# A hybrid decoder block on one core: w_out in two passes over the token tiles, an expert load moved between them, and expert rows summed in DRAM by accumulating scatters

**Trace summary.** How to read it: one execution, slowest core, us unless ns; L and a number is a source line. 1 busy time by engine, 2 the same in 40 slices (tenths; PEclk the granted TensorE clock), 3 DMA queues, 4 the chain that set the end, 5 groups by cost and what they waited for, 6 DMA issues and landing times.

```text
span 1598.8 us, 18306 instructions
## 1 busy us (share of the span) xinstructions
PE 1403.5 (88%) x7838; PEld 810.2 (51%) x7838; DVE 491.7 (31%) x918; ACT 187.8 (12%) x368; POOL 239.5 (15%) x236
## 2 busy tenths in 40 slices
PE   8999999999999999999878778877877777777786
PEld 7888544555554456555444344444444444444442
DVE  2799977445322135311111110111111111111114
ACT  3004214222210011000000000000000000000001
POOL 1003803533220000111101101110110111111000
PEclk9999999999999999999999999999999999999999
DMA  7224221111118408999999999999999999999974
GB/s 221 73 86 159 74 84 53 53 53 53 53 53 293 188 31 361 408 424 424 424 426 423 425 424 426 426 424 426 424 424 425 425 424 426 425 426 425 425 307 183
DMA packets 72449, 467.97 MB, mean 293 GB/s; under 512 B 15004, under 2 KB 23512, under 8 KB 48303
## 3 DMA queue, kind: packets, MB, share of 16 engines
q1 hardware_dynamic: 62351, 456.38, 69.4%
q0 software_dynamic: 10000, 10.40, 1.9%
q10 hardware_dynamic: 16, 0.00, 0.0%
HBM read 466.33 MB, written 24.64 MB: 307 GB/s over the span
## 4 chain that ended last, share of the span: by engine, by line
PE 50%; DMA 47%; DVE 2%; issue 1%; ACT 0%; POOLq 0%; POOL 0%; SPq 0%; DVEq 0%; ACTq 0%
DMA arena<-w_ed 20%; PE PS L637 16%; DMA arena<-w_eg 15%; DMA arena<-w_eu 12%; PE PS L561 8%; PE PS L855 7%; PE PS L762 3%; PE PS L654 3%; PE PS L870 3%; PE PS L698 2%; PE PS L536 1%; PE PS L951 0%; PE PS L955 0%; PE PS L720 0%; PE PS L577 0%
## 5 line engine op out<-in xcount | busy, mean ns | idle before, releaser
L855 PE MATMUL PS<-arena 128*64 128x256 f32 x4096 | 496.5, 393 | 101.9 <-DMA arena<-w_eg 80.3
L855 PEld LDWEIGHTS PS<-arena 128*64 128x64 f32 x4096 | 302.9, 135 | 296.9 <-issue 130.9
L870 PE MATMUL PS<-arena 128*64 128x512 f32 x1024 | 233.3, 596 | 63.7 <-DMA arena<-w_ed 63.7
L637 PE MATMUL PS<-arena 128*128 128x512 f32 x576 | 251.4, 593 | 0.7 <-ACT arena L1002 0.7
L1800 DVE COPY arena<-PS 128x256 f32<-128x256 f32 x64 | 27.2, 425 | 536.9 <-PE PS L864 536.7
L870 PEld LDWEIGHTS PS<-arena 128*64 128x64 f32 x1024 | 79.6, 136 | 189.6 <-issue 186.7
L637 PEld LDWEIGHTS PS<-arena 128*128 128x128 f32 x576 | 108.0, 190 | 128.4 <-issue 127.1
L1417 DVE SCALAR_TENSOR_TENSOR arena<-arena 128x512 f32<-128x512 f32 x240 | 167.1, 773 | 0.0
L1277 POOL DMA_INDIRECT y_rows<-arena,to_rows x62 | 62.1, 1002 | 681.5 <-ACT arena L1141 672.7
L561 PE MATMUL PS<-arena 128*128 128x264 f32 x608 | 136.3, 386 | 0.0
L561 PEld LDWEIGHTS PS<-arena 128*128 128x128 f32 x608 | 115.4, 190 | 20.1 <-issue 0.4
(11 more groups left out here) (227 smaller groups left out, 834.1 us busy)
## 6 DMA issues: line engine op xcount, KB each, us to landing
arena<-w_eg SPq DMA_DIRECT2D x64, 2048.0 KB, 47.5
arena<-w_eu SPq DMA_DIRECT2D x64, 2048.0 KB, 46.8
arena<-w_ed SPq DMA_DIRECT2D x64, 2048.0 KB, 47.1
arena<-w_in SPq DMA_DIRECT2D x10, 2048.0 KB, 7.8
arena<-w_in SPq DMA_DIRECT2D x8, 1024.0 KB, 9.5
y_rows<-arena SPq DMA_DIRECT2D x8, 512.0 KB, 12.0
arena<-w_pw SPq DMA_DIRECT2D x2, 2048.0 KB, 7.8
arena<-w_out SPq DMA_DIRECT2D x2, 2048.0 KB, 16.4
```

What stands on the lines that cost most here:

```text
L637: t = pe.matmul(PS[:, b, :], w[:, k, P * c:P * c + P], moving[:, k, 0:T], start=(k == 0), stop=(k == KT - 1))
L855: t = pe.matmul(PS[CAP * g:CAP * g + CAP, bank, 256 * a:256 * a + 256], xv[:, k, col0:col0 + CAP], w[:, k, g], start=(k == 0), stop=(k == ...
L870: t = pe.matmul(PS[CAP * g:CAP * g + CAP, 6 + e, :], hT[e][:, j % 2, j // 2, :], w[:, j, 512 * g:512 * g + 512], start=(j == 0), stop=(j = ...
```

**Timings so far.**

| what | value |
|---|---|
| time, median of 3 | 1602.29 us (1600.33 to 1602.43) |
| the profiled execution's own time | 1600.63 us |
| its span in the trace | 1598.8 us |
| TensorE busy | 1403.5 us (88%) |
| VectorE, ScalarE, GpSimd busy | 491.7, 187.8, 239.5 us |
| DMA | 467.97 MB, mean 293 GB/s |
| chain that ended last | PE 50%, DMA 47%, DVE 2%, issue 1% |

**Computes.**

```python
h = h + (g_a * branch_a + g_b * branch_b) @ w_out[i]      # 1024 x 1024
hn2 = rmsnorm(h, norm2_g[i]).reshape(B * L, D_MODEL)
y = hier_moe(hn2, ...)                                    # below
h = h + y.reshape(B, L, D_MODEL)
return rmsnorm(h, final_norm_g)[:, N_META:, :]

# hier_moe
g_w, g_idx = lax.top_k(softmax(xf @ w_rg + b_rg), 1)      # one group of 8
top_p, top_i = lax.top_k(softmax(logits of the group's 8 experts), 2)
weights = g_w * top_p / sum(top_p)
expert_id = g_idx * 8 + top_i
...
yb = (silu(xblk @ w_gate[e]) * (xblk @ w_up[e])) @ w_down[e]   # each 1024 x 512 or 512 x 1024
y = einsum('tk,tkd->td', weights, y_slot)
```

**Change tried.** It has two parts. First, w_out is run in two passes: column half 0 of all four tiles, then column half 1. Transposes and logits are split into halves too, so that the first half of each tile's transpose follows the first pass. The first ring chunk of w_out is thereby free after the first pass, and the expert load number 6 is issued on it instead of after the whole projection. Second, the buffer of expert rows has one row per token instead of two: each row's routing weight is multiplied in on VectorE when the expert's hidden vector is made (the 0.5 of SwiGLU becomes a per-row weight), and the scatter adds to DRAM instead of overwriting it. Each scatter now waits until the scatter of the expert before it has landed. The index matmul has 128 columns instead of 66, the clearing and the reading back have half the bytes, and the diagonal matmuls are gone. The blocks for overflowing experts change in the same way.

```diff
-        y_d = nc.dram_tensor("y_rows", (2 * T * 2, 512), FP).ap()
+        y_d = nc.dram_tensor("y_rows", (T * 2, 512), FP).ap()
...
-        AB = view(MID + D + 512, 8 * (NE + 2))
+        AB = view(SC, 8 * 2 * NE)
...
# SyncE
-                    for a in range(8):
+                    for a in range(NT):
                         sp.dma_start(y_clear[a], view(QE, D)).then_inc(sem("y_cleared"), 16)
...
             expert_load(5)
+            used(sp, len(chunks) - 2)
+            expert_load(6)
             used(sp, len(chunks) - 1)
-            expert_load(6)
             expert_load(7)
             expert_load(8)
...
             for i in range(NT):
-                for k in range(2):
-                    sp.dma_start(yt[2 * i + k], y_of[k, i]).then_inc(sem(f"y_back{i}"), 16)
+                sp.dma_start(yt[i], y_of[i]).then_inc(sem(f"y_back{i}"), 16)
...
# TensorE
+            def out_part(i, j, a):
+                w = chunk_ready(C_OUT + j)
+                if a == 0:
+                    out_bank[0] = next_single()
+                for k in range(4 * a, 4 * a + 4):
+                    t = pe.matmul(PS[:, out_bank[0], :], GT[:, k, P * i:P * i + P], w[:, k, :], start=(k == 0), stop=(k == KT - 1))
+                if a:
+                    t.then_inc(sem("single_done"), 1)
...
             out_half(0, 0)
+            out_half(1, 0)
+            turn_h2(0, 0)
+            out_half(2, 0)
+            turn_h2(1, 0)
+            out_half(3, 0)
+            turn_h2(2, 0)
             out_half(0, 1)
-            out_half(1, 0)
-            turn_h2(0)
-            out_half(1, 1)
-            logits(0)
-            out_half(2, 0)
-            turn_h2(1)
-            out_half(2, 1)
-            logits(1)
-            out_half(3, 0)
-            turn_h2(2)
+            turn_h2(3, 0)
+            out_part(1, 1, 0)
+            turn_h2(0, 1)
+            out_part(1, 1, 1)
+            logits(0, 0)
+            logits(0, 1)
+            out_part(2, 1, 0)
+            turn_h2(1, 1)
+            out_part(2, 1, 1)
+            logits(1, 0)
+            logits(1, 1)
+            out_part(3, 1, 0)
+            turn_h2(2, 1)
+            out_part(3, 1, 1)
+            logits(2, 0)
+            logits(2, 1)
+            logits(3, 0)
+            turn_h2(3, 1)
             ranks(0)
-            out_half(3, 1)
-            turn_h2(3)
-            logits(2)
-            logits(3)
+            logits(3, 1)
...
-                    slots_by_row(6, OR, AB, NE + 2).then_inc(sem("idx_done"), 1)
+                    slots_by_row(6, OR, AB, 2 * NE).then_inc(sem("idx_done"), 1)
...
                     for g in range(2):
-                        pe.matmul(PS[:, 2 * i + g, :], spread[e]..., ysb[e]..., start=(e == 0), stop=False)
-                pe.wait_ge(sem(f"y_back{i}"), 32)
-                for g in range(2):
-                    t = pe.matmul(PS[:, 2 * i + g, :], diag_w[:, i, :], yt[2 * i + 1][:, 512 * g:512 * g + 512], start=False, stop=True)
+                        t = pe.matmul(PS[:, 2 * i + g, :], spread[e]..., ysb[e]..., start=(e == 0), stop=(e == 1))
...
# GpSimd
                 pool.wait_ge(sem(f"y_taken{e}"), n // 2 + 1)
+                if n:
+                    pool.wait_ge(sem(f"y_stored{1 - e}"), 16 * ((n - 1) // 2 + 1))
                 pool.nop().then_inc(sem("dma_index"), 1)
                 pool.indirect_dma_start(y_d, bass.IndirectOffsetOnAxis(ap=to_rows[:, n:n + 1], axis=0), ysb[e], None,
-                                        bounds_check=4 * T - 1, oob_is_err=False).then_inc(sem(f"y_stored{e}"), 16)
+                                        bounds_check=2 * T - 1, oob_is_err=False, compute_op=ALU.add).then_inc(sem(f"y_stored{e}"), 16)
...
+            pool.wait_ge(sem("idx_done"), 1)
             link(pool.memset(xg, 0.0))
...
# VectorE: order of the routing
             add_half(0, 0)
+            add_half(1, 0)
+            take_hT(0, 0)
+            add_half(2, 0)
+            take_hT(1, 0)
+            add_half(3, 0)
+            take_hT(2, 0)
             add_half(0, 1)
             finish_h(0)
-            add_half(1, 0)
-            take_hT(0)
+            take_hT(3, 0)
+            take_hT(0, 1)
             rms(0, NT + 2)
             add_half(1, 1)
             finish_h(1)
             take_logits(0)
-            add_half(2, 0)
-            take_hT(1)
+            take_hT(1, 1)
             rms(1, NT + 3)
             add_half(2, 1)
             finish_h(2)
             take_logits(1)
+            take_hT(2, 1)
             route(0)
-            add_half(3, 0)
-            take_hT(2)
             rms(2, NT + 4)
-            first_onehots(0)
             add_half(3, 1)
             finish_h(3)
-            take_hT(3)
             take_logits(2)
+            take_hT(3, 1)
+            first_onehots(0)
             rms(3, NT + 5)
             take_logits(3)
             route(1)
...
-            tt(ab3[:, :, NE:NE + 2], A8[:, :, NE - 2:NE], each(view(PRM, 8), 2), ALU.mult)
+            tt(ab3[:, :, NE:2 * NE], A8, each(view(PRM, 8), NE), ALU.mult)
...
-                dve.scalar_tensor_tensor(out=hid[e], in0=hid[e], scalar=0.5, in1=ps[:, 256:512], op0=ALU.mult,
+                dve.scalar_tensor_tensor(out=hid[e], in0=hid[e], scalar=weight, in1=ps[:, 256:512], op0=ALU.mult,
                                          op1=ALU.mult).then_inc(sem("h_ready" + s), 1)
...
-            half_swiglu(0, 0, "0")
             dve.wait_ge(sem("idx_done"), 1)
-            s0, inv, tok = indices(6, NE)
+            half_weights(w_tab, 6, NE)
+            half_swiglu(0, 0, "0", weight_of(0))
+            tok = indices(6, NE)
...
             def add_first(i):
-                dve.wait_ge(sem(f"y_back{i}"), 32)
-                dve.scalar_tensor_tensor(out=xr[:, i, :], in0=yt[2 * i], scalar=wgt[0][:, i:i + 1], in1=xr[:, i, :],
-                                         op0=ALU.mult, op1=ALU.add).then_inc(sem("first_added"), 1)
+                dve.wait_ge(sem(f"y_back{i}"), 16)
+                dve.tensor_tensor(xr[:, i, :], xr[:, i, :], yt[i], ALU.add).then_inc(sem("first_added"), 1)
```

More of the change, by code:

```diff
@@ L201, in program @@
         MID = BF + 8192
-        hT_r = [view(MID + D * i, D, "p (k t) -> p k t", k=KT) for i in range(2)]
+        hT_low = [view(MID + 512 * i, 512, "p (k t) -> p k t", k=4) for i in range(NT)]
+        hT_high = [view(TH + 512 * i, 512, "p (k t) -> p k t", k=4) for i in range(2)]
+        hT_r0 = view(MID, D, "p (k t) -> p k t", k=KT)
         assert MID + 2 * D + 16 <= SC
@@ L216, in arr @@
             return view(at, n, pattern, **kw)
-        squares = view(TH, D)
         oh = arr(32, "p (i g) -> p i g", i=NT)
@@ L254, in program @@
         OR = view(MID + D, 512)
-        AB = view(MID + D + 512, 8 * (NE + 2))
-        OR_over, AB_over = view(MID + 1536, 512), view(MID + 768, 128)
+        AB = view(SC, 8 * 2 * NE)
+        OR_over, AB_over = view(MID + 1536, 512), view(MID + 768, 256)
+        w_tab = view(MEAN, NE)
+        w_over = view(MEAN + NE, 16)
+        w_now = view(MEAN + NE + 16, 1)
         ends = view(MID + D, 16 * NE, "p (b e) -> p b e", b=16)
@@ L281, in program @@
         ysb = [view(MID + D + 512 * i, 512) for i in range(2)]
-        C_SLOT, Y_SLOTS, F_SLOT, OVER_SLOTS = 182 % NSLOTS, (183 % NSLOTS, 184 % NSLOTS), 185 % NSLOTS, (190 % NSLOTS, 191 % NSLOTS, 189 % NSLOTS)
+        C_SLOT, Y_SLOT, F_SLOT, OVER_SLOTS = 182 % NSLOTS, 183 % NSLOTS, 185 % NSLOTS, (190 % NSLOTS, 191 % NSLOTS, 189 % NSLOTS)
         spread = [wslot[C_SLOT][:, 512 * e:512 * e + 512] for e in range(2)]
-        diag_w = wslot[C_SLOT][:, 1024:1536].rearrange("p (i t) -> p i t", i=NT)
         token_no = wslot[C_SLOT][:, 1536:2048]
         fgb = wslot[C_SLOT][:, 2048:3072]
-        yt = [wslot[Y_SLOTS[i // 4]][:, D * (i % 4):D * (i % 4) + D] for i in range(8)]
+        yt = [wslot[Y_SLOT][:, D * i:D * i + D] for i in range(NT)]
         fin = [wslot[F_SLOT][:, D * i:D * i + D] for i in range(NT)]
@@ L290, in program @@
         last_tok = view(PRM + 280, 2)
-        last_w = view(PRM + 282, 2)
         win_c = w_in.rearrange("(k p) c -> p k c", p=P)
@@ L506, in _ @@
                 sp.nop()
-            sp.wait_ge(sem("weights_used"), 185)
+            sp.wait_ge(sem("weights_used"), 184)
             sp.wait_ge(sem("y_stored0"), 16 * (NE // 2 - 1))
             sp.wait_ge(sem("y_stored1"), 16 * (NE // 2 - 1))
-            y_of = y_d.rearrange("(k i p g) c -> k i p (g c)", k=2, i=NT, g=2)
+            y_of = y_d.rearrange("(i p g) c -> i p (g c)", i=NT, g=2)
             for i in range(NT):
-                for k in range(2):
-                    sp.dma_start(yt[2 * i + k], y_of[k, i]).then_inc(sem(f"y_back{i}"), 16)
+                sp.dma_start(yt[i], y_of[i]).then_inc(sem(f"y_back{i}"), 16)
                 if i == 0:
@@ L757, in _ @@
             pe.wait_ge(sem("mix_ready"), 8)
-            def out_half(i, j):
[L759 to L787, removed]
+            out_bank = [0]
@@ new lines, in out_part @@
```

(118 more changed lines are left out.)

**Effect.** Slower: a run takes 0.9% more time than it did.

| | time, median | ratio to before, 95% interval | span of the profiled execution |
|---|---|---|---|
| before | 1602.36 us | | 1598.8 us |
| after | 1615.93 us (1615.2 to 1616.63) | 1.009 (1.0078 to 1.0102) | 1614.4 us |

What follows compares the result with a forecast made beforehand. From about 657 us the expert weight stream (DMA at 424 to 426 GB/s) was taken as the bound. Routing +5, shorter end -4 and scatter reads +4 gave +5, from 1602.3 to 1607 us, range 1597 to 1619.

Steps and rivals of the forecast that it cites:

- The accumulating scatters read about 4 MB more; at 425 GB/s at most 10 us; I take 4.: Expert weight stream: extra reads of the accumulating scatters lengthen it by 4 us, at most about 10 on a full DMA.
- Waiting for the previous scatter costs nothing.: Scatters between experts: one lands in about 8 us and an expert takes 15, so the wait costs nothing.
- The early load buys nothing.: Load 6, ahead of routing: loads 6 to 8 finish by about 618 us, next issue 621.05; earlier issue only lengthens the gap.
- The routing path gets about 5 us longer.: Routing before the unbroken stream: last logits 2.4 us later, index matmuls +1.6, SwiGLU, weight table and wider one-hots +1.1; about +5.
- The end gets 4 us shorter.: Kernel end: diagonal matmuls leave TensorE, about -3 us after VectorE becomes the bound, and -1 for halved read-back bytes.

**Why the prediction was right in direction, and where its terms missed.**

It forecast 1607 us (+5) in a range of 1597 to 1619, slower as the likeliest outcome; measured were 1615.93 us (+13.6). The main cause of the loss is the adding itself: with the same scatters and the same waits but plain writes, the stream of expert weights was 909.4 us long, as in the kernel before (909.3), against 923.7 us with adding, and the kernel took 1604.61 us instead of 1615.93. The direction was forecast with its reasons; that the time still lies in the range owes more to the width of the range, as the largest term came out above its own stated maximum.

- **"The accumulating scatters read about 4 MB more; at 425 GB/s at most 10 us; I take 4."** This term was mis-sized, and its upper bound was wrong: it measured 14.4 us. The bound priced the reading of the rows at the rate of the weight loads, spread evenly over the DMA engines. Neither holds. With every row skipped and the scatters and their waits kept, the stream was 895.0 us long, so the 4.13 MB of added rows cost 28.7 us. Their packets alone took about 21 us on each of the 16 engines (2.7% of the span against 1.4%), where plain writes of the rows took about 8 us (1.9% against 1.4%). The engines also finish less evenly: in the 40 us before the last weights land, the DMA share was 0.80 with the rows skipped, 0.67 with plain writes and in the kernel before, and 0.50 with adding, and the last landing waits for the slowest engine. Which engines lag, and why, the traces do not show.
- **"Waiting for the previous scatter costs nothing."** Right for the time, though not because every scatter has landed by then. With adding, a scatter landed after 11.1 us in the median instead of 8.2 us, and GpSimd did wait for one before 10 of the 62 (91.4 us in all, at most 11.4), although an expert takes about 15 us on average. With all rows skipped it also waited ten times (87.3 us), and that stream was the shortest of all, 895.0 us; the DMA engines were full in both (share 1.01 from 700 to 1500 us), so the scatters held back left none without work. The Trainium skill, "DMA: Bandwidth & Descriptors", section "Rules for kernel authors", says that an accumulating DMA reads its destination and writes it later, so that another DMA's write that lands in between is lost, and that the earlier DMA's semaphore has to be waited for. By that rule these waits are needed; no run here took them away.
- **"The early load buys nothing."** Right within the noise. With the two passes and the early load alone, load 6 was issued at 569 us instead of 602 us, the stream kept its 909.4 us, and the kernel took 1603.92 us against 1601.07 us before on that chip. With the load alone put back in the changed kernel the stream was 923.6 us and the kernel took 1617.17 us; the 1.2 us more stand ahead of the stream, where a store of token rows took 11.3 us behind three loads instead of 9.7 us behind two. DMA had nothing else to do in that gap; it could only have helped if the next issue had waited for loads 6 to 8, and it waits for the routing.
- **"The routing path gets about 5 us longer."** Right in kind, too small: 7.9 us. The last logits came 2.7 us later (610.24 instead of 607.56; the forecast was 2.4), behind the choice for the first two tiles on VectorE. The index matmuls added 1.4 us (the forecast 1.6) and the weight table with the first SwiGLU 1.0 us (1.1). What was not in the sum: a wait of 1.9 us of VectorE for the store of tile 2's rows, and 0.9 us for the third expert's gate product (6.34 us instead of 5.44). The store is where the two parts of the change meet. The second part puts the one-hot table into the buffer that the store reads. The first part makes the store late: 608.11 instead of 598.00 us, behind the loads issued at about 603 us, where it lands after 9.7 us; in the kernel before, the three stores issued ahead of those loads landed after 3.0 us in the median, and the fourth, behind them, after 10.5 us. With the accumulating rows alone, w_out in its old order, there was no such wait. With the choice for the first two tiles moved ahead of tile 2's transpose copy, and the last normalisation ahead of the first one-hots, the logits were back at 607.36 us and yet the unbroken stream began only 1.4 us earlier, because the store then took 11.5 us; the kernel took 1614.92 us. The Trainium skill, "DMA: Bandwidth & Descriptors", section "SWDGE vs HWDGE vs iDMA", says that each DMA engine takes turns between the queues of the two kinds of issue; by that, a store from GpSimd shares the engines with SyncE's loads in flight, and these traces agree (3.0 us on idle engines, 9.7 to 11.5 us behind loads).
- **"The end gets 4 us shorter."** The mechanism was right, and from the last landing to the last residual add it measured -3.7 us (20.0 to 16.3 us): VectorE took over as the bound once the diagonal matmuls had left TensorE. Another 3.0 us came where the prediction had nothing: from the issue of the last output store to the end of the execution it is 6.9 us before and 3.9 us after. It goes with the adding (6.9 us with plain writes); the cause stays open.

Summed up in the spans of the two traces: +7.9 (routing) +14.4 (adding) -3.7 (shorter end) -3.0 (close) = +15.6 us; in the medians 13.6 us. The direction of each of its terms was read rightly; the sum, +5 against +13.6, missed by 8.6 us, mostly by the price of an added row (14.4 against 4).

**What to carry to other kernels.**

- Before a plain scatter is turned into an accumulating one in a kernel whose DMA is full, do not price the rows by their bytes at the rate of large loads: here the packets of 4.13 MB took about 8 us on each engine when written and 21 us when added, and the lagging engines came on top. A run with all rows skipped gives the price. Here the adding took 14.4 us of the stream to save 3.7 us of work at the end (6.7 with the close).
- A transfer moved into a gap of DMA gains nothing if the first transfer after the gap waits for something else: look at what releases that one.
- When a new table is put into a buffer that a store still reads, that store joins the chain of waits, and if loads are issued just ahead of it it takes longer: here 9.7 us instead of 3.0.

**What the runs showed of the hardware that was not expected.**

- **An added row costs DMA time far above its bytes.** By the shares that their queue took of the engines (2.7, 1.9 and, with all rows skipped, 1.4%), the packets of 4.13 MB of rows cost about 21 us on each of the 16 engines when the rows were added and about 8 us when they were written. 62 accumulating scatters with 4.13 MB of rows cost the stream 28.7 us against the same scatters with all rows skipped, and 14.4 us against plain writes. Each has 64 packets more than a plain one, rows or not (13968 against 10000 in all); GpSimd spends 1.57 instead of 1.00 us on issuing one.
- **The DMA engines do not finish together.** They are full (share 1.01) until some 20 to 40 us before the last weights land; over the last 40 us the share is 0.67 before the change and with plain writes, 0.50 with adding and 0.80 with all rows skipped. A mean share of 16 engines thus hides the engine that sets the time.
- **The close of an execution.** From the last output store's issue to the end of the span it is 6.9 us with plain scatters (the kernel before, the two passes alone, and the changed kernel with plain writes) and 3.9 to 4.0 us with accumulating ones (the changed kernel, the rows alone, and the scatters that name no row). The store itself lands after 2.6 us in both; after that the traces show nothing that works, and the cause stays open.
- **The clock after a short idle time.** The same 32 matmuls of the third expert's gate took 3.84 us with the rows alone and 5.44, 6.34 and 6.51 us before the change, after it and with the two passes alone, each time behind 1.7 to 1.9 us of waiting. In the changed kernel the granted clock was 0.66 from 650 to 660 us, part of it thus at the lower of the two levels (1.2 of 2.4 GHz); with the rows alone it was 1.00. This stands ahead of the unbroken stream, so it goes straight into the span: 2.5 us between two kernels that do the same work there. What made the clock differ after so similar a wait is not shown.
